# Two accumulators for a depthwise convolution, and its first tap on ScalarE, in a hybrid decoder trunk

## The chip, the cores and the metric

The kernel runs on one NeuronCore of a Trainium2 chip. The metric is the device time of one execution in microseconds; lower is better. Engines are named TensorE (PE in the profile), VectorE (DVE), ScalarE (ACT), GpSimd (POOL) and SyncE (SP), which issues most DMAs here.

## The reference, cut to what matters

One step of a two-layer decoder over a prompt of 1024 positions and 8 samples of 8 positions, all in float32 with 2048 features. Layer 0 is a Conformer convolution mixer, layer 1 attention over a window of 128.

```python
def conv_mixer(u, buf, w_in, conv_w, conv_b, ln_g, ln_b, w_out):
    z = u @ w_in
    a, b, gate = jnp.split(z, 3, axis=-1)
    c = a * jax.nn.sigmoid(b)
    full = jnp.concatenate([buf.astype(c.dtype), c], axis=1)
    y = lax.conv_general_dilated(      # depthwise, 31 taps
        full, conv_w[:, None, :].astype(c.dtype), window_strides=(1,), padding='VALID',
        dimension_numbers=('NWC', 'WIO', 'NWC'), feature_group_count=D_CONV)
    y = y + conv_b
    y = jax.nn.silu(layer_norm(y, ln_g, ln_b))
    out = (y * jax.nn.silu(gate)) @ w_out
    return out, full[:, -(CONV_WIDTH - 1):]
...
def swa_sample(q, k_all, v_all, qpos, kpos, sinks):
    ...
    o = jnp.einsum('bkgqj,bjkd->bqkgd', p.astype(v_all.dtype), v_all)
```

## The kernel before

Activations lie feature-major: 128 features on the partitions, the 1088 positions (1024 of the prompt, 64 of the samples) along the free axis, in 16 blocks of features. A float32 product is made of three matmuls in fp32r: high part times high part, high times rest, rest times high. The activations' parts are u_hi and u_lo, the weights' parts w_hi and w_lo. A weight tile makes 128 output features from 2048 inputs: 16 blocks times 3 chunks of positions times 3 matmuls, 144 matmuls. It comes in four quarters. Of each quarter SP loads w_raw, ScalarE rounds it to w_hi (`split_w`, L739) as soon as TensorE is through with the quarter of the tile before, and GpSimd makes the rest, w_lo (`rest_w`, L1021). There is one buffer for each quarter. TensorE's outputs go in turn to the PSUM tensors z_even and z_odd.

The convolution loop (`glu(j)` on each engine, j = 0 to 15) takes two tiles a turn. Tile 2j gives the sigmoid's input b in z_even, tile 2j+1 gives a in z_odd. VectorE multiplies z_odd by the sigmoid (`sig`) into cp, a row of 30 zeros and 1024 positions in SBUF, and into cs for the samples. Then it does the prompt's convolution: 31 taps, each over 1024 columns of cp shifted by one, summed in aux1, which is two banks of PSUM. After tap 15 it reads the next z_even (`read_z`, L1269). ScalarE copies the finished sum to y_st and squares it (`read_conv`, L767 to L771), stores y_st by DMA, and GpSimd adds y_st and y_sq to running sums for the layer norm (`add_y`, L1071, L1072). GpSimd does the samples' convolution itself (L1094 to L1106), over 4 samples at a time, in products and a tree of sums.

The order on ScalarE in one turn is: sigmoid; w_hi of quarters 0 to 2 of tile 2j+2; `read_conv(j - 1)`; w_hi of quarter 3; a wait for z_odd to be read; two DMA issues (state outputs); w_hi of the four quarters of tile 2j+3. The order on GpSimd is: the product of sig with the RMS factor (L1077); w_lo of the four quarters of tile 2j+2; `add_y(j - 1)`; w_lo of quarters 0 and 1 of tile 2j+3; the samples' convolution; w_lo of quarters 2 and 3. SP waits for the samples' result of the turn before (ys_ready), then loads the next state (L332) and after it the eight w_raw quarters (L311). TensorE asks only for w_lo and for z_even or z_odd to have been read.

After the loop TensorE does two gate tiles (32 and 33), then waits for the last `add_y` and sums over partitions for the layer norm (L564, L565); the norm's factors follow on VectorE and ScalarE.

In layer 1, four times (once a group of heads), `sample_values` multiplies the samples' attention weights by cached values (vc, 128 rows deep) and by new values (vn, 8 rows deep). Two halves p of the output's partitions and 8 samples give 16 places in z_even.

## Time and profile before

| | |
|---|---|
| median of 3 runs | 3223.34 us (3221.12 to 3225.04) |
| the profiled execution | 3221.12 us, its span 3219.5 us |
| TensorE busy | 3056.6 us, 95% |
| VectorE busy | 1417.9 us, 44% |
| ScalarE busy | 833.4 us, 26% |
| GpSimd busy | 1373.7 us, 43% |
| granted TensorE clock, mean | 0.98 of full speed |

The shares are means over all stages: in the convolution loop, from about 63 to 845 us, VectorE is busy for nine tenths of the time, later hardly at all. A busy TensorE is one with matmuls in flight, so its pace is better read from the count of matmuls in a stretch. In rows of the timeline the first number is the start in microseconds from the span's beginning, the second how long the instructions of the row took together, xN how many they are, and the bracket how long the engine was idle before and what ended that. One engine's next instruction can begin before the last one's recorded end.

### The profile page before, as it was taken

Reading aid. Unit: us, or ns where it says so; the run is one execution under the profiler, and the core shown is the slowest. Engines: PE = TensorE matmul, PEld = TensorE weight load, DVE = VectorE, ACT = ScalarE, POOL = GpSimd, SP = SyncE. Lnnn points to the kernel's source line nnn. Section 1 sums busy time; section 2 is a strip of 40 time slices with the busy share of each in tenths; the row PEclk is TensorE's granted clock in tenths of the full one; section 3 lists DMA queues with packets and bytes.
Section 4 is the critical chain, followed back from the end, with each engine's and each line's share of the span. In section 5 each row is a group of like instructions: output and inputs, shape, how many; then the busy total and the mean of one; then the engine's idle time right before and its main releaser. Section 6 shows DMA issues by size and latency. Waiting matters only on the chain.

```text
span 3219.5 us, 50442 instructions
## 1 busy us (share of the span) xinstructions
PE 3056.6 (95%) x19117; PEld 2948.4 (92%) x19117; DVE 1417.9 (44%) x1729; ACT 833.4 (26%) x1692; POOL 1373.7 (43%) x1153
## 2 busy tenths in 40 slices
PE   6999999999999999999778999999999999899995
PEld 6999999999899999999758998898899899799995
DVE  6888988989711131000280234334434433500043
ACT  5111111111212232222241223223222222422332
POOL 2555655655433334333352433333233333244475
PEclk9999999999999999999899999999999999899998
DMA  5122222222132252222372211111111211432386
GB/s 163 50 68 61 63 58 62 64 55 70 64 101 91 89 174 83 66 71 66 107 259 89 67 42 47 54 48 49 52 49 43 59 46 46 161 92 88 107 301 216
DMA packets 171676, 284.86 MB, mean 88 GB/s; under 512 B 62008, under 2 KB 72504, under 8 KB 171576
## 3 DMA queue, kind: packets, MB, share of 16 engines
q1 hardware_dynamic: 127328, 222.48, 23.1%
q10 hardware_dynamic: 41912, 52.32, 4.5%
q0 software_dynamic: 2352, 8.88, 0.7%
q8 instruction: 60, 0.98, 0.1%
q14 instruction: 24, 0.20, 0.0%
HBM read 218.44 MB, written 67.15 MB: 89 GB/s over the span
## 4 chain that ended last, share of the span: by engine, by line
PE 66%; DVE 13%; issue 7%; POOL 5%; ACT 4%; DMA 3%; SPq 0%; ACTq 0%; DVEq 0%; POOLq 0%
PE z_even L514 11%; PE z_even L515 11%; PE z_even L517 11%; PE z_odd L514 10%; PE z_odd L515 10%; PE z_odd L517 10%; POOL w_lo L1021 3%; DVE aux L1316 2%; DMA work<-conv_scratch 2%; ACT work L939 1%; DVE work L1414 1%; POOL work L1130 1%; DVE work L1417 1%; DVE work L1420 1%; DVE work L1392 1%
## 5 line engine op out<-in xcount | busy, mean ns | idle before, releaser
L1021 POOL TENSOR_TENSOR w_lo<-w_raw,w_hi 128x512 fp32r<-128x512 f32 x528 | 693.9, 1320 | 1486.4 <-ACT w_hi L739 1485.7
L514 PE MATMUL z_even<-u_hi,w_hi 128*128 128x364 f32 (+1 forms) x2784 | 926.8, 333 | 88.0 <-POOL u_lo L1182 33.3
L514 PE MATMUL z_odd<-u_hi,w_hi 128*128 128x364 f32 (+1 forms) x2784 | 930.0, 334 | 22.5 <-POOL w_lo L1021 22.5
L515 PE MATMUL z_even<-u_lo,w_hi 128*128 128x364 f32 (+1 forms) x2784 | 923.1, 332 | 0.0
L515 PE MATMUL z_odd<-u_lo,w_hi 128*128 128x364 f32 (+1 forms) x2784 | 915.8, 329 | 0.0
L739 ACT ACTIVATE w_hi<-w_raw 128x512 fp32r<-128x512 f32 x528 | 331.2, 630 | 1743.3 <-PE z_even L517 867.5
L1316 DVE SCALAR_TENSOR_TENSOR aux<-work,cols,aux 128x1024 f32<-128x1024 f32 x480 | 618.8, 1289 | 62.6 <-DVE aux L1316 4.1
L517 PE MATMUL z_even<-u_hi,w_lo 128*128 128x364 f32 (+1 forms) x2784 | 636.8, 330 | 0.0
L517 PE MATMUL z_odd<-u_hi,w_lo 128*128 128x364 f32 (+1 forms) x2784 | 631.9, 328 | 0.0
L514 PEld LDWEIGHTS z_even<-u_hi,w_hi 128*128 128x128 f32 x2784 | 531.4, 191 | 105.7 <-issue 34.7
L514 PEld LDWEIGHTS z_odd<-u_hi,w_hi 128*128 128x128 f32 x2784 | 525.5, 189 | 57.0 <-issue 42.1
L515 PEld LDWEIGHTS z_even<-u_lo,w_hi 128*128 128x128 f32 x2784 | 531.9, 191 | 0.4 <-issue 0.3
L515 PEld LDWEIGHTS z_odd<-u_lo,w_hi 128*128 128x128 f32 x2784 | 526.3, 189 | 0.1
L517 PEld LDWEIGHTS z_even<-u_hi,w_lo 128*128 128x128 f32 x2784 | 488.3, 190 | 0.0
L517 PEld LDWEIGHTS z_odd<-u_hi,w_lo 128*128 128x128 f32 x2784 | 483.6, 188 | 0.0
L1259 DVE TENSOR_SCALAR work<-z_even 128x364 f32<-128x364 f32 (+1 forms) x6 | 2.9, 530 | 658.3 <-PE z_even L542 658.3
L1269 DVE TENSOR_TENSOR work<-z_even,work 128x364 f32<-128x364 f32 (+1 forms) x126 | 59.5, 528 | 505.5 <-PE z_even L517 505.4
L1013 POOL TENSOR_TENSOR w_raw<-w_raw,cols 128x512 f32<-128x512 f32 x144 | 148.2, 1040 | 18.6 <-DMA branch_scratch<-work 18.6
L1130 POOL TENSOR_TENSOR work<-work 128x1088 f32<-128x1088 f32 x16 | 42.6, 2660 | 151.7 <-ACT work L803 139.0
L939 ACT ACTIVATE work<-work 128x128 f32<-128x128 f32 x272 | 104.9, 387 | 0.0
L1269 DVE TENSOR_TENSOR work<-z_odd,work 128x364 f32<-128x364 f32 (+1 forms) x78 | 36.9, 528 | 147.6 <-PE z_odd L517 147.4
L1102 POOL TENSOR_TENSOR work<-work 128x480 f32<-128x480 f32 (+3 forms) x128 | 90.3, 706 | 10.0
(145 smaller groups left out, 2070.5 us busy)
## 6 DMA issues: line engine op xcount, KB each, us to landing
w_raw<-in_w SPq DMA_DIRECT2D x528, 256.0 KB, 2.7
work<-in_x SPq DMA_DIRECT2D x32, 544.0 KB, 5.8
work<-branch_scratch SPq DMA_DIRECT2D x31, 544.0 KB, 5.3
conv_scratch<-work ACTq DMA_DIRECT2D x16, 544.0 KB, 2.8
work<-conv_scratch SPq DMA_DIRECT2D x16, 544.0 KB, 3.7
resid_scratch<-work ACTq DMA_DIRECT2D x16, 544.0 KB, 6.5
branch_scratch<-work ACTq DMA_DIRECT2D x16, 512.0 KB, 2.6
branch_scratch<-work POOLq DMA_DIRECT2D x15, 544.0 KB, 3.0
```

What stands on the lines that cost most here:

```text
L514: pe.matmul(o, w_hi[:, q, at:at + P], chunk(u_hi[:, k, :], c), start=(i == 0), stop=False)
L515: pe.matmul(o, w_hi[:, q, at:at + P], chunk(u_lo[:, k, :], c), start=False, stop=False)
L517: mm = pe.matmul(z[:, c, 0:CHUNKS[c][1]], w_lo[:, q, at:at + P], chunk(u_hi[:, k, :], c), start=False, stop=(i == KT - 1))
L739: act.activation(w_hi[:, q, :], w_raw[:, q, :], ACT.Copy).then_inc(w_hi_ready, 1)
L939: ins = act.activation(sc[u][:, i, :], sc[u][:, i, :], ACT.Exp, scale=HD ** -0.5, bias=st[:, 4 + i:5 + i], accum_out=st[:, 16 + i:17 + i])
L1013: pool.tensor_tensor(w_raw[:, q, :].rearrange("p (k c) -> p k c", k=4), w_raw[:, q, :].rearrange("p (k c) -> p k c", k=4), cols[:, gain + ...
L1021: pool.tensor_tensor(w_lo[:, q, :], w_raw[:, q, :], w_hi[:, q, :].bitcast(F32), ALU.subtract).then_inc(w_lo_ready, 1)
L1102: pool.tensor_tensor(pm[:, :, 0:m], pm[:, :, 0:m], pm[:, :, other:other + m], ALU.add).then_inc(pool_step, 1)
L1130: pool.tensor_tensor(s_st0, yb0[par], gg0[par], ALU.mult).then_inc(s_ready, 1)
L1269: ins = dve.tensor_tensor(chunk(out, c), z[:, c, 0:CHUNKS[c][1]], chunk(by, c), ALU.mult)
L1316: ins = dve.scalar_tensor_tensor(out=aux1, in0=cp[:, i:i + TP], scalar=cols[:, bass.ds(C_CW + j * CW + i, 1)], in1=aux1, op0=ALU.mult, op1 ...
L1392: dve.tensor_tensor(h_st[i % 4], h_st[i % 4], x_in[i % 3], ALU.add).then_inc(h_ready, 1)
```

## The change

Three edits. The taps: ScalarE now does tap 0, bias included, into aux1, in its order between the wait for z_odd's reading and the two DMA issues. VectorE does tap 1 as a product into a new SBUF row, odd_taps, and then taps 2 to 30: even ones are added in aux1 (PSUM), odd ones in odd_taps (SBUF). Each waits for the tap two before it instead of the one before. A last sum adds the two rows. Reading: the square is taken from aux1 instead of from the copy, and the semaphore conv_read goes. The samples' values: for each place the deep and the shallow matmul now follow each other as a closed pair, where before all 16 deep ones came first.

```diff
-        (r_a, sig, y_st, y_sq, acc_y, acc_y2, cp, cs_flat, ys, prod) = places(
-            T, T, T, T, T, T, TP + 32, SB * SEG, TS, 4 * SS * CW)
+        (r_a, sig, y_st, y_sq, acc_y, acc_y2, cp, cs_flat, ys, prod, odd_taps) = places(
+            T, T, T, T, T, T, TP + 32, SB * SEG, TS, 4 * SS * CW, TP)
...
-                for b in range(SB):
-                    for p in range(2):
-                        pe.matmul(out(p, b), vc[:, b, :], pp[:, 2 * p + b // 4, 32 * (b % 4):32 * (b % 4) + 32],
-                                  start=(b == 0), stop=False, skip_group_check=True)
-                for b in range(SB):
-                    for p in range(2):
-                        mm = pe.matmul(out(p, b), vn[0:SS, b, :],
-                                       pc[0:SS, 2 * p + b // 4, 32 * (b % 4):32 * (b % 4) + 32],
-                                       start=False, stop=(b == SB - 1), skip_group_check=True)
+                for i in range(4):
+                    p, bh = i // 2, i % 2
+                    for r in range(4):
+                        b = 4 * bh + r
+                        o = z_even[HD * p:HD * p + HD, 1, 32 * b:32 * b + 32]
+                        pe.matmul(o, vc[:, b, :], pp[:, i, 32 * r:32 * r + 32], start=True, stop=False)
+                        mm = pe.matmul(o, vn[0:SS, b, :], pc[0:SS, i, 32 * r:32 * r + 32], start=False, stop=True)
...
-                act.activation(y_st[:, 0:TP], aux1, ACT.Copy).then_inc(conv_read, 1)
+                act.activation(y_st[:, 0:TP], aux1, ACT.Copy)
                 act.activation(y_st[:, TP:T], ys, ACT.Identity, bias=bias)
-                act.wait_ge(conv_read, j + 1)
-                act.activation(y_sq[:, 0:TP], y_st[:, 0:TP], ACT.Square)
+                act.activation(y_sq[:, 0:TP], aux1, ACT.Square)
...
                 act.wait_ge(z_read, 2 * j + 2)
+                act.activation(aux1, cp[:, 0:TP], ACT.Identity, scale=cols[:, bass.ds(C_CW + j * CW, 1)],
+                               bias=cols[:, bass.ds(C_CB + j, 1)]).then_inc(tap0_ready, 1)
...
-                ge(dve, conv_read, j)
-                dve.tensor_scalar(aux1, cp[:, 0:TP], cols[:, bass.ds(C_CW + j * CW, 1)],
-                                  cols[:, bass.ds(C_CB + j, 1)], ALU.mult, ALU.add).then_inc(tap, 1)
-                for i in range(1, CW):
-                    dve.wait_ge(tap, (CW - 1) * j + i)
-                    ins = dve.scalar_tensor_tensor(out=aux1, in0=cp[:, i:i + TP],
-                                                   scalar=cols[:, bass.ds(C_CW + j * CW + i, 1)], in1=aux1,
-                                                   op0=ALU.mult, op1=ALU.add)
-                    if i < CW - 1:
-                        ins.then_inc(tap, 1)
-                    else:
-                        ins.then_inc(conv_ready, 1)
+                dve.tensor_scalar(odd_taps, cp[:, 1:1 + TP], cols[:, bass.ds(C_CW + j * CW + 1, 1)], None,
+                                  ALU.mult).then_inc(tap, 1)
+                dve.wait_ge(tap0_ready, j + 1)
+                for i in range(2, CW):
+                    if i > 2:
+                        dve.wait_ge(tap, (CW - 1) * j + i - 2)
+                    acc = odd_taps if i % 2 else aux1
+                    dve.scalar_tensor_tensor(out=acc, in0=cp[:, i:i + TP],
+                                             scalar=cols[:, bass.ds(C_CW + j * CW + i, 1)], in1=acc,
+                                             op0=ALU.mult, op1=ALU.add).then_inc(tap, 1)
                     if i == CW // 2 and nxt:
                         read_z(2 * j + 2, z_even, sig, r_a)
+                dve.wait_ge(tap, (CW - 1) * j + CW - 1)
+                dve.tensor_tensor(aux1, aux1, odd_taps, ALU.add).then_inc(conv_ready, 1)
```

## Rows read from the trace of the kernel before

In the first group the columns are the stretch, its length, then busy time and (in brackets) records of TensorE, its weight loads, VectorE, ScalarE and GpSimd, then granted clock, share of the DMA engines and GB/s. In rows of one line, three durations are minimum, median and maximum in nanoseconds.

**Rows 1.** Stretches: one in the convolution loop, one with VectorE silent.
```profile
600.00:700.00 100.00, 100.00 (x608) 100.00 (x607) 89.89 (x80) 17.86 (x27) 59.35 (x59) 1.00 0.21 59
...
1300.00:1500.00 200.00, 200.00 (x1213) 200.00 (x1212) 0.00 (x0) 41.49 (x82) 65.92 (x43) 1.00 0.21 69
```

**Rows 2.** Timeline, TensorE: tile 33 begins, and the sums behind the loop begin.
```profile
820.87 0.33 PE L514 MATMUL z_odd<-u_hi,w_hi 128*128 128x364 f32 x1
...
847.65 0.88 PE L564 MATMUL aux<-work,ones 128*128 128x364 f32 x2 [2.84 <-POOL work L1072]
```

**Rows 3.** Timeline, VectorE, 730 to 880 us.
```profile
750.02 0.54 DVE L1302 TENSOR_TENSOR work<-z_odd,work 128x364 f32<-128x364 f32 x1 [0.27 <-DVE aux L1316]
...
753.27 21.36 DVE L1316 SCALAR_TENSOR_TENSOR aux<-work,cols,aux 128x1024 f32<-128x1024 f32 x15
774.54 1.41 DVE L1269 TENSOR_TENSOR work<-z_even,work 128x364 f32<-128x364 f32 x3
...
797.47 0.54 DVE L1302 TENSOR_TENSOR work<-z_odd,work 128x364 f32<-128x364 f32 x1
...
800.38 39.72 DVE L1316 SCALAR_TENSOR_TENSOR aux<-work,cols,aux 128x1024 f32<-128x1024 f32 x30
```

**Rows 4.** One line, L1316, the taps on VectorE.
```profile
L1316 DVE SCALAR_TENSOR_TENSOR aux<-work,cols,aux x480: 1277/1289/1293, 86.6 to 838.8; 128x1024 f32<-128x1024 f32 x160
```

**Rows 5.** Timeline, ScalarE, 730 to 880 us.
```profile
749.94 1.03 ACT L767 ACTIVATE work<-aux 128x1024 f32<-128x1024 f32 x1 [5.55 <-DVE aux L1316]
...
753.01 0.63 ACT L739 ACTIVATE w_hi<-w_raw 128x512 fp32r<-128x512 f32 x1 [0.62 <-ACT work L771]
```

**Rows 6.** Timeline, GpSimd, 730 to 880 us.
```profile
778.39 2.55 POOL L1077 TENSOR_TENSOR work<-work 128x1088 f32<-128x1088 f32 x1
...
802.55 2.55 POOL L1071 TENSOR_TENSOR work<-work 128x1088 f32<-128x1088 f32 x1
...
809.88 1.30 POOL L1021 TENSOR_TENSOR w_lo<-w_raw,w_hi 128x512 fp32r<-128x512 f32 x1 [1.02 <-ACT w_hi L739]
811.13 2.61 POOL L1094 TENSOR_TENSOR work<-work,cols 128x248 f32<-128x248 f32 x4
...
823.41 2.55 POOL L1021 TENSOR_TENSOR w_lo<-w_raw,w_hi 128x512 fp32r<-128x512 f32 x2
```

**Rows 7.** Timeline, SP's queue, 745 to 800 us.
```profile
776.16 0.56 SPq L332 DMA_DIRECT2D work<-in_state  x1
```

**Rows 8.** Timeline, VectorE, 14 to 24 us: two SBUF inputs, GpSimd idle.
```profile
21.34 1.34 DVE L1281 SCALAR_TENSOR_TENSOR u_lo<-work,cols,u_hi 128x1088 fp32r<-128x1088 f32 x1
22.61 1.28 DVE L1288 TENSOR_TENSOR work<-work 128x1088 f32<-128x1088 f32 x1
23.81 1.34 DVE L1281 SCALAR_TENSOR_TENSOR u_lo<-work,cols,u_hi 128x1088 fp32r<-128x1088 f32 x1
```

**Rows 9.** Timelines of VectorE and GpSimd at three places where both run.
```profile
13.33 2.17 POOL L1021 TENSOR_TENSOR w_lo<-w_raw,w_hi 128x512 fp32r<-128x512 f32 x1 [1.33 <-ACT w_hi L739]
14.38 2.27 DVE L1281 SCALAR_TENSOR_TENSOR u_lo<-work,cols,u_hi 128x1088 fp32r<-128x1088 f32 x1
...
1212.03 9.61 DVE L1372 TENSOR_TENSOR u_lo<-work,u_hi 128x1088 fp32r<-128x1088 f32 x4 [2.18 <-ACT u_hi L828]
1213.60 9.17 POOL L1021 TENSOR_TENSOR w_lo<-w_raw,w_hi 128x512 fp32r<-128x512 f32 x4
...
1605.44 2.49 POOL L1182 TENSOR_TENSOR u_lo<-work,u_hi 128x1088 fp32r<-128x1088 f32 x1 [2.37 <-ACT u_hi L887]
1605.46 3.62 DVE L1392 TENSOR_TENSOR work<-work 128x1088 f32<-128x1088 f32 x1
```

**Rows 10.** One line, L1392, residual sums on VectorE.
```profile
L1392 DVE TENSOR_TENSOR work<-work x16: 1291/3620/3625, 1598.1 to 1668.6; 128x1088 f32<-128x1088 f32 x16
```

**Rows 11.** Timeline, TensorE, 2768.5 to 2774 us: one sample_values.
```profile
2768.30 1.13 PE L662 MATMUL z_even<-work 128*64 128x32 f32 x32 [0.23 <-DVE work L1436]
2769.35 1.12 PE L666 MATMUL z_even<-work 8*64 8x32 f32 x32
```

More of the change, by code:

```diff
@@ L225, in trunk_kernel @@
         hist_in = sem("hist_in")
-        conv_read = sem("conv_read")
+        tap0_ready = sem("tap0_ready")
         conv_ready = sem("conv_ready")
@@ L656, in sample_values @@
                 pe.sem_inc(pe_passed, 1)
-                def out(p, b):
-                    return z_even[HD * p:HD * p + HD, 1, 32 * b:32 * b + 32]
-                for b in range(SB):
-                    for p in range(2):
-                        pe.matmul(out(p, b), vc[:, b, :], pp[:, 2 * p + b // 4, 32 * (b % 4):32 * (b % 4) + 32],
-                                  start=(b == 0), stop=False, skip_group_check=True)
-                for b in range(SB):
-                    for p in range(2):
-                        mm = pe.matmul(out(p, b), vn[0:SS, b, :],
-                                       pc[0:SS, 2 * p + b // 4, 32 * (b % 4):32 * (b % 4) + 32],
-                                       start=False, stop=(b == SB - 1), skip_group_check=True)
+                for i in range(4):
[5 more added lines that the diff above has]
+                        mm = pe.matmul(o, vn[0:SS, b, :], pc[0:SS, i, 32 * r:32 * r + 32], start=False, stop=True)
                 mm.then_inc(pv_done, 1)
```

## The prediction

> **What bounds the kernel now.** I read the engines' shares first, then the stretches, then the chain of waits, and only then single instructions. The edit to the taps lies in the convolution loop, from about 63 to 845 us. There TensorE issues 608 matmuls in 100 us, and in a later stretch in which VectorE does nothing at all it issues 1213 in 200 us [rows 1]. The two rates are the same: in this loop TensorE is the bound, VectorE's work doesn't disturb it, and one turn of the loop, two weight tiles of 144 matmuls, takes 288 / 6.07 = 47.45 us. All times t below count from the moment TensorE starts tile 2j+2; for j = 15 that is one tile (23.7 us) before the row at 820.87 [rows 2], so 797.15.
>
> VectorE is nearly as long. It reads z_odd at 750.02 and again at 797.47, a period of 47.45 us without a hole [rows 3]. One tap has the next one 1.43 us behind it ((21.36 - 1.29) / 14), in the last convolution, which stands outside the loop, 1.325 us ((39.72 - 1.29) / 29). So 31 taps are 44 us, and the rest is the two reads of z. TensorE never waits for this inside the loop. It waits once, behind it: the last convolution ends at 840.1, its sums are added by 847.6, TensorE has been through since about 844.75, and loses 2.84 us [rows 2]. That is all that shorter taps can give back.
>
> GpSimd is the engine to watch. Per turn it makes 8 w_lo, 3 products or sums over 1088 columns, and the samples' convolution in its small steps, in a fixed order. The sample work starts at t = 14.0 (811.13), as the w_lo ahead of it must wait for ACT at t = 12.7, and w_lo of quarter 2 of tile 2j+3 is ready at 823.41 + 1.27, t = 27.5 [rows 6]. TensorE wants it half a tile into 2j+3, t = 23.7 + 11.9 = 35.6. Its slack is 8.1 us.
>
> **Part 1, the taps.** Removed: the chain of 30 taps of which each waits for the last. Put in its place: tap 0 on ScalarE, tap 1 as a product into SBUF, 29 taps in turn on two accumulators, and a sum at the end. VectorE still has 31 instructions of 1024 columns. Two neighbours no longer depend on each other. The nearest rows for this are a scalar_tensor_tensor whose neighbour is free: 1088 columns start to start in 22.61 - 21.34 = 1.27 us [rows 8], for 1024 columns 1.20. Bounds: 1.13 (the tensor_tensor beside it, 1.20 for 1088) and the 1.325 of the dependent taps. I take 1.20, the same operation.
>
> The Trainium skill has a rule against a gain here ("VectorE: DVE Perf Modes", The DRAIN you can't avoid): the next operation doesn't start until the pipe is empty, whether or not a semaphore stands between. By that the taps would stay at 1.3 us; the rows show 1.27 start to start for an instruction whose own duration is 1.34, so part of it does go.
>
> Without any disturbance a turn on VectorE is then: z_odd read from t = 0.3, tap 1 beside tap 0 on ScalarE, tap 2 at 3.3 (753.27 - 750.02 = 3.25, and ScalarE's 1.03 for 1024 columns [rows 5] behind the z_odd read at 1.8 gives 3.1). Fourteen taps end at 20.1. The read of z_even that stands there has to wait for TensorE until 24.0; it takes 1.4. Fifteen taps and the sum: 14 x 1.20 + 1.3 + 1.3 = 19.4, end at 44.8 of 47.45. VectorE would get 2.7 us of air.
>
> Now the price. The odd accumulator lies in SBUF, so tap 1 and the 14 odd taps work on SBUF alone, with two SBUF inputs for the 14. Every such instruction in this trace that meets a GpSimd instruction waits for it to end, and the other way round. L1392 takes 1.29 us alone and 3.62 us where a GpSimd sum of 2.49 us runs, so it waited 2.33; four VectorE differences and four w_lo (1.29 alone) that meet take 2.29 us a pair, each in turn; the scalar_tensor_tensor L1281 is at 2.27 instead of 1.34 beside a w_lo that itself takes 2.17 [rows 9, 10]. The old tap, with one input and its output in PSUM, doesn't: all 480 lie between 1277 and 1293 ns while GpSimd is 60% busy [rows 1, 4]. So the even taps are free, the odd ones not. One odd tap keeps GpSimd out for 2.29 - 1.15 = 1.1 to 1.2 us.
>
> Those rows show exclusion for a whole instruction. The Trainium skill says the same with its reason ("SBUF — State Buffer", SBUF: two separate sides): one read and write pair is shared by the two engines and held for the full instruction when VectorE has two SBUF inputs. What it adds is tap 1: a one-input product in a two-port mode would take the pair too. Nothing below rests on tap 1's own length.
>
> On VectorE: a GpSimd instruction of up to 1.2 us fits beside the even tap, so w_lo and the sample steps cost an odd tap 0.1 at most; the three of 2.5 us [rows 6] cost 1.3 each. Two of them fall ahead of the z_even read: 14 taps end at 20.1 + 2.6 + 0.4 = 23.1, still before 24.0, hidden. Behind it one, and some 0.5 of small ones: the turn ends at 44.8 + 1.8 = 46.6. Hidden, by 0.9 us.
>
> On GpSimd: the start of the sample work moves from t = 14.0 to 15.5 (one odd tap is in the way of w_lo, one more behind it, less what the idle microsecond there takes up), and between it and w_lo of quarter 2 six odd taps come in (11, 13, 15, then, after the pause for z_even, 17, 19, 21). Ready at 27.5 + 1.5 + 6 x 1.2 = 36.2 against 35.6: TensorE waits 0.6 us. Low end: 27.5 + 1.0 + 6 x 1.1 = 35.1, nothing. High end: 2.5 later and 8 taps, 39.6, a wait of 4.0. I take 0.6. It happens in turns 0 to 14, in turn 15 the wait behind the loop swallows it: 15 x 0.6 = 9.0 us.
>
> Who is late next: the samples' result comes some 8 us later, and SP's queue holds the state's load and all w_raw loads of the next two tiles behind it (it went at 776.16, t = 26.5 [rows 7]). From 34.5 they give a w_lo at 44.4, wanted at 47.45. Tap 0 stands in ScalarE's queue ahead of two DMA issues and of w_hi, which isn't wanted before t = 5.95 (6.0 with TensorE's quarter); it ends at 3.1. It also stands behind the reading of the convolution before, 2.8 us, and one w_hi (749.94 to 753.64 [rows 5]). If the convolution ends only at the turn's end, tap 2 comes at 5.2 instead of 3.3. With an end at 46.6 of a turn of 48.05 it doesn't.
>
> Behind the loop: the last convolution ends at t = 3.3 + 33.6 + 2.6 + 3.0 = 42.5 instead of 42.95, the wait there moves by 0.4 us.
>
> **Part 2, reading the convolution.** The square is taken from PSUM instead of from the copy, and a wait between two ScalarE instructions goes. 1.03 and 1.05 us stay as they are; Nothing: ScalarE's idle time covers it, 5.55 us ahead of this reading [rows 5]; without that cover it is 0.1 us a turn.
>
> **Part 3, the samples' values.** The same 64 matmul records per group, in another order: 2.2 us for 64, four groups [rows 11], so 8.7 us in all. Each loads its own weights before and after. Zero; if alternation of the deep and the shallow weight cost as much again, +8.7, and a gain can't pass 2.
>
> **Sum.** 9.0 - 0.4 + 0 + 0 = +8.6 us. The profiled execution took 3221.12 (span 3219.5), 2.2 under the median 3223.34; on the median it gives 3232.
>
> **Rivals.** (a) All is hidden. GpSimd's slack of 8.1 holds and the wait behind the loop shrinks by up to 2.84: 3220 to 3226, not slower. For it: the low end above is 35.1 against 35.6. Against it: half a microsecond decides, and each odd tap more is 1.2. (b) The loop closes on itself: w_lo late, the convolution ends at the turn's end, ScalarE's reading comes between it and tap 0, tap 2 at 5.2, the adds 3 us later, w_lo of quarter 2 at 38 and more. Then a turn costs 2 to 4 us more: 15 x 3 = 45, 3268. It decides from the point where the convolution ends after t = 45.5 or so in a turn of 47.45; my 46.6 in 48.05 leaves 1.5. (c) The overlap doesn't come (1.325 a tap): the turn is 3.6 us longer on VectorE, 50.2, and with it the loop: 15 x 2.8 = 42, 3265. Against it [rows 8]. (d) A tap with two SBUF inputs in fp32 runs at half rate: 14 x 1.07 = 15 us a turn, an end at 61.6 instead of 46.6, 15 x 14.1 = 212 us, 3435. The Trainium skill warns of that ("Vector Engine (DVE) Microarchitecture Reference", Points that are easy to get wrong). L1281 is such an instruction at 1.34 us for 1088 columns, which speaks against it here. (e) Faster by more than 0.2%: the wait of 2.84 isn't enough, TensorE itself would have to issue faster, and [rows 1] show no more speed with VectorE silent.
>
> **How the numbers follow.** Forecast, TensorE held 0.2 to 1.5 us a turn (3226 to 3246): 0.42, of which 0.13 below 3229.8. (a) 0.26, (b) 0.17, (c) 0.07, (d) 0.02, (e) 0.06. A measurement of this kernel tells about 0.2%, 6.4 us, from no change: same 0.26 + 0.13 = 0.39, slower 0.29 + 0.26 = 0.55, faster 0.06. Range 3217 to 3278: from (a)'s lower end with some spread to beyond (b)'s middle; the forecast's own is 3226 to 3246.
>
> **What would show it.** Taps about 1.20 us apart where GpSimd is idle (else (c)). Odd taps of 2 us and more beside GpSimd's sums, even ones unchanged. w_lo of 2 us and more in the loop; before, 1.30. In the loop a new wait of z_odd's matmuls for w_lo, some 15 times 0.6 us. The z_odd read of VectorE waiting for TensorE, not the reverse. If odd taps and GpSimd overlap freely, the argument is wrong as a whole and (a) holds; if TensorE's wait is 2 us or more a turn, the closing of the loop, (b), was underrated.

## The result: 2.3% slower, and the profile after

The changed kernel takes 3297.72 us (median of 4 runs, 3295.47 to 3302.31), the kernel before in the same comparison 3224.19 us (median of 4). The ratio is 1.0231 with a 95% interval of 1.0213 to 1.0249. The forecast was 3232 with a range to 3278. The profiled execution has a span of 3294.8 us, 75.3 more than before.

Two marks split the difference. The sums behind the loop began at 847.65 before [rows 2] and begin at 905.18 now, 57.5 us later. The last group of sample values began at 2768.30 [rows 11] and now at 2841.16, 72.9 later. So the loop costs 57.5. The first three groups of sample values and what lies around them cost 15.4, and 2.4 more come from the beginning of the fourth group to the end.

First the loop as a whole. The view is the table of stretches, its columns as in [rows 1].

```profile
600.00:700.00 100.00, 95.18 (x566) 94.58 (x565) 95.84 (x76) 17.26 (x26) 78.09 (x57) 0.98 0.19 51
...
474.00:480.00 6.00, 4.43 (x17) 4.43 (x18) 6.00 (x4) 1.26 (x2) 5.96 (x4) 0.72 0.62 177
...
624.00:636.00 12.00, 10.74 (x65) 10.44 (x64) 12.00 (x9) 1.90 (x3) 11.77 (x9) 1.00 0.33 98
```

TensorE issues 566 matmuls in the 100 us in which it issued 608 [rows 1]. GpSimd is busy for 78 us instead of 59, with a little less work in the stretch, VectorE for 96 instead of 90. One turn has become 51.35 us long; TensorE's own is 47.57 (two tiles of 23.78). The timeline of TensorE shows where it loses them, one turn from tile to tile:

```profile
437.78 0.33 PE L514 MATMUL z_even<-u_hi,w_hi 128*128 128x364 f32 x1
...
461.56 0.33 PE L514 MATMUL z_odd<-u_hi,w_hi 128*128 128x364 f32 x1
...
475.57 0.55 PE L514 MATMUL z_odd<-u_hi,w_hi 128*128 128x364 f32 x1 [1.95 <-POOL w_lo L1017]
...
489.12 0.33 PE L514 MATMUL z_even<-u_hi,w_hi 128*128 128x364 f32 x1
...
905.18 0.99 PE L564 MATMUL aux<-work,ones 128*128 128x364 f32 x2 [4.26 <-POOL work L1068]
```

The tile into z_even takes its 23.78 us. The one into z_odd takes 27.56: it waits 1.95 us for w_lo of quarter 2, the very wait that the prediction named, and after it the granted clock is down for a few microseconds (0.72 on the mean of 474 to 480, in the fence before), which costs the other 1.8. The sum of TensorE's waits in 60 to 905 us gives the total: 14 waits for w_lo, of which 13 lie in the loop and the last, 3.8 us, in tile 33 behind it. Before, the loop has no such wait.

```profile
PE z_odd L514 <- POOL w_lo L1017: 34.1, 14, 3.8
```

TensorE's wait isn't the cause, though, and neither is its clock. In the turn of VectorE from 593.8 to 645.3 us TensorE waits only 1.26 us and its clock stays at 1.00 (the row of 624 to 636), and that turn is 51.49 us long all the same. VectorE's timeline of the turn shown above (L1298 reads z_odd, L1307 is tap 1, L1314 the taps, L1265 reads z_even, L1320 is the last sum):

```profile
440.79 0.54 DVE L1298 TENSOR_TENSOR work<-z_odd,work 128x364 f32<-128x364 f32 x1
...
442.44 0.75 DVE L1307 TENSOR_SCALAR work<-work,cols 128x1024 f32<-128x1024 f32 x1 [0.17 <-DVE work L1303]
445.79 1.29 DVE L1314 SCALAR_TENSOR_TENSOR aux<-work,cols,aux 128x1024 f32<-128x1024 f32 x1 [2.59 <-ACT aux L778]
446.98 2.52 DVE L1314 SCALAR_TENSOR_TENSOR work<-work,cols 128x1024 f32<-128x1024 f32 x1
449.43 1.27 DVE L1314 SCALAR_TENSOR_TENSOR aux<-work,cols,aux 128x1024 f32<-128x1024 f32 x1
...
454.11 2.38 DVE L1314 SCALAR_TENSOR_TENSOR work<-work,cols 128x1024 f32<-128x1024 f32 x1
...
457.61 1.78 DVE L1314 SCALAR_TENSOR_TENSOR work<-work,cols 128x1024 f32<-128x1024 f32 x1
...
463.44 1.27 DVE L1314 SCALAR_TENSOR_TENSOR work<-work,cols 128x1024 f32<-128x1024 f32 x1
...
467.10 1.41 DVE L1265 TENSOR_TENSOR work<-z_even,work 128x364 f32<-128x364 f32 x3
...
477.71 3.59 DVE L1314 SCALAR_TENSOR_TENSOR work<-work,cols 128x1024 f32<-128x1024 f32 x1
...
490.81 1.23 DVE L1320 TENSOR_TENSOR aux<-aux,work 128x1024 f32<-128x1024 f32 x1
492.14 0.54 DVE L1298 TENSOR_TENSOR work<-z_odd,work 128x364 f32<-128x364 f32 x1
```

The read of z_odd, which used to start 0.4 to 0.5 us behind the end of its tile, starts 3.0 us behind it (440.79 against 437.78), and neither read has a wait for TensorE in its bracket. VectorE, with its waits for GpSimd in it, sets the turn; TensorE follows. An even tap is as short as ever (1.27), an odd one is 1.27 where GpSimd leaves it alone and 1.8, 2.4, 2.5 or 3.6 where it doesn't. The other turns of the trace look alike: from 183.9 to 748 us the waits of the odd taps are 9.0 to 9.1 us in each turn but one, where they are 8.0. Between the sum's end and tap 2 stands ScalarE, whose timeline shows the prediction's rival (b) step by step: reading, w_hi, tap 0.

```profile
440.88 1.03 ACT L762 ACTIVATE work<-aux 128x1024 f32<-128x1024 f32 x1 [8.22 <-DVE aux L1320]
...
442.04 1.02 ACT L764 ACTIVATE work<-aux 128x1024 f32<-128x1024 f32 x1
...
443.91 0.63 ACT L734 ACTIVATE w_hi<-w_raw 128x512 fp32r<-128x512 f32 x1 [0.62 <-PE z_even L517]
...
444.45 1.19 ACT L778 ACTIVATE aux<-work,cols 128x1024 f32<-128x1024 f32 x1
```

GpSimd can't start its row of w_lo, sums and samples before that w_hi either (it has been idle for 10 us), and then it meets one odd tap after the other. L1067 and L1068 are the running sums, L1090 and L1098 the samples, L1073 the product of sig:

```profile
444.62 1.30 POOL L1017 TENSOR_TENSOR w_lo<-w_raw,w_hi 128x512 fp32r<-128x512 f32 x1 [10.01 <-ACT w_hi L734]
445.88 2.55 POOL L1067 TENSOR_TENSOR work<-work 128x1088 f32<-128x1088 f32 x1
448.38 3.53 POOL L1068 TENSOR_TENSOR work<-work 128x1088 f32<-128x1088 f32 x1
451.87 3.53 POOL L1017 TENSOR_TENSOR w_lo<-w_raw,w_hi 128x512 fp32r<-128x512 f32 x2
455.37 4.56 POOL L1090 TENSOR_TENSOR work<-work,cols 128x248 f32<-128x248 f32 x4
...
465.41 3.59 POOL L1090 TENSOR_TENSOR work<-work,cols 128x248 f32<-128x248 f32 x4 [0.18 <-POOL work L1102]
...
474.25 3.49 POOL L1017 TENSOR_TENSOR w_lo<-w_raw,w_hi 128x512 fp32r<-128x512 f32 x2
477.70 2.52 POOL L1073 TENSOR_TENSOR work<-work 128x1088 f32<-128x1088 f32 x1
```

Four products of the samples take 4.56 us where they took 2.61 [rows 6]. The tap of 3.59 us at 477.71 asked 0.01 us after L1073 had begun and waited for all of it, as L1392 did in [rows 9]. The Trainium skill says the same ("SBUF — State Buffer", SBUF: two separate sides): whichever of the two instructions begins first keeps the other out for its whole length. The trace agrees, 3.59 against 1.27. An output in SBUF isn't enough for that: the read of z_even at 467.10 writes SBUF but has one input in PSUM, and it takes 1.41 us beside GpSimd's products of 465.41, as it does at 897.58 with GpSimd idle.

Last the sample values, TensorE's timeline of the first group (L662 deep, L663 shallow; compare [rows 11]):

```profile
2074.81 0.27 PE L662 MATMUL z_even<-work 128*64 128x32 f32 x2 [0.22 <-DVE work L1432]
...
2075.24 0.30 PE L662 MATMUL z_even<-work 128*64 128x32 f32 x2
2075.47 0.30 PE L663 MATMUL z_even<-work 8*64 8x32 f32 x2
2075.70 0.30 PE L662 MATMUL z_even<-work 128*64 128x32 f32 x2
...
2082.15 0.42 PE L663 MATMUL z_even<-work 8*64 8x32 f32 x2
```

Each of the 32 matmuls of a group leaves two records. Two records now take 0.23 us, 115 ns each, where 32 took 1.05 (33 ns each). From 2080 on they take 0.35: the clock stands at its lower level there (granted 0.50 in 2080 to 2090). This first group of 64 records takes some 8.5 us instead of 2.2, the other three take 9.4 to 9.9. That drop of the clock behind a group was there before as well (0.66 in 2018 to 2028); the longer group now reaches into it.

### The profile page after: what moved, and what is told of

It reads as the page before. It is cut to its first block, busy times and chain, and to the rows that moved or that the text cites. A ratio compares the mean times of both kernels' runs of the same rounds, so it can differ in the third digit from the quotient of the medians.

```text
span 3294.8 us, 50429 instructions
## 1 busy us (share of the span) xinstructions
PE 3107.7 (94%) x19117; PEld 2987.6 (91%) x19117; DVE 1503.7 (46%) x1729; ACT 850.9 (26%) x1708; POOL 1551.4 (47%) x1153
## 4 chain that ended last, share of the span: by engine, by line
PE 47%; POOL 16%; issue 15%; DVE 13%; ACT 4%; DMA 4%; SPq 0%; POOLq 0%; ACTq 0%; DVEq 0%
PE z_even L514 8%; PE z_even L515 8%; PE z_even L517 8%; PE z_odd L514 7%; PE z_odd L515 7%; PE z_odd L517 6%; POOL w_lo L1017 6%; POOL work L1098 3%; POOL work L1090 3%; DMA work<-conv_scratch 2%; ACT work L935 1%; DVE work L1410 1%; DVE work L1413 1%; POOL work L1126 1%; DMA work<-out_scratch 1%
## 5 line engine op out<-in xcount | busy, mean ns | idle before, releaser
L1017 POOL TENSOR_TENSOR w_lo<-w_raw,w_hi 128x512 fp32r<-128x512 f32 x528 | 748.4, 1426 | 1368.6 <-ACT w_hi L734 1368.0
L514 PE MATMUL z_odd<-u_hi,w_hi 128*128 128x364 f32 (+1 forms) x2784 | 940.8, 338 | 53.5 <-POOL w_lo L1017 53.5
L515 PE MATMUL z_odd<-u_lo,w_hi 128*128 128x364 f32 (+1 forms) x2784 | 925.3, 332 | 0.0
L514 PEld LDWEIGHTS z_odd<-u_hi,w_hi 128*128 128x128 f32 x2784 | 532.8, 191 | 91.9 <-POOL w_lo L1017 49.7
L515 PEld LDWEIGHTS z_odd<-u_lo,w_hi 128*128 128x128 f32 x2784 | 533.7, 192 | 0.1
L1314 DVE SCALAR_TENSOR_TENSOR work<-work,cols 128x1024 f32<-128x1024 f32 x224 | 421.4, 1881 | 0.0
L1314 DVE SCALAR_TENSOR_TENSOR aux<-work,cols,aux 128x1024 f32<-128x1024 f32 x240 | 306.6, 1277 | 38.1 <-ACT aux L778 38.0
L1265 DVE TENSOR_TENSOR work<-z_even,work 128x364 f32<-128x364 f32 (+1 forms) x126 | 59.4, 526 | 495.9 <-PE z_even L517 495.8
L1098 POOL TENSOR_TENSOR work<-work 128x480 f32<-128x480 f32 (+3 forms) x128 | 152.4, 1191 | 10.0
L1090 POOL TENSOR_TENSOR work<-work,cols 128x248 f32<-128x248 f32 x128 | 130.3, 1049 | 2.9 <-POOL work L1102 2.9
```

The source lines that it names most:

```text
L514: pe.matmul(o, w_hi[:, q, at:at + P], chunk(u_hi[:, k, :], c), start=(i == 0), stop=False)
L515: pe.matmul(o, w_hi[:, q, at:at + P], chunk(u_lo[:, k, :], c), start=False, stop=False)
L1017: pool.tensor_tensor(w_lo[:, q, :], w_raw[:, q, :], w_hi[:, q, :].bitcast(F32), ALU.subtract).then_inc(w_lo_ready, 1)
L1090: ins = pool.tensor_tensor(pr[:, b], win, cols[:, bass.ds(C_CW + j * CW, CW)].unsqueeze(1).to_broadcast([P, SS, CW]), ALU.mult)
L1098: pool.tensor_tensor(pm[:, :, 0:m], pm[:, :, 0:m], pm[:, :, other:other + m], ALU.add).then_inc(pool_step, 1)
L1265: ins = dve.tensor_tensor(chunk(out, c), z[:, c, 0:CHUNKS[c][1]], chunk(by, c), ALU.mult)
```

## The experiments

**The theories.** L: taps with two SBUF inputs and GpSimd keep each other out, and these waits make VectorE's turn longer than TensorE's. Its rival C: it is the way over ScalarE, tap 0 behind the reading of the convolution, and the SBUF row is innocent. Within L, later, G: the turn is closed over GpSimd's two running sums; and S: all of GpSimd's work counts, the small steps too. For the sample values: the alternation of deep and shallow weights, the halves of the output, or a matmul that follows into the place just written.

Thirteen kernels, each compared with the kernel before on the same chip (medians there 3221.8 to 3224.9 us). "Turn" is the mean period of the z_odd reads between about 230 and 800 us, "odd tap" the mean length of a tap into SBUF in 100 to 800 us.

| kernel | us | ratio, 95% interval | turn | odd tap |
|---|---|---|---|---|
| taps alone | 3279.32 | 1.0172, 1.0155 to 1.0189 | 51.2 | 1901 ns |
| sample values alone | 3241.31 | 1.0057, 1.004 to 1.0074 | | |
| halves in PSUM, tap 0 on ScalarE | 3222.83 | 0.9996, 0.9986 to 1.0006 | 47.6 | none |
| one accumulator, in SBUF | 3463.49 | 1.0744, 1.0726 to 1.0763 | 62.8 | 1822 ns (all) |
| GpSimd's sums in quarters | 3239.84 | 1.0051, 1.0033 to 1.0068 | 48.2 | 1540 ns |
| tap 0 on VectorE | 3281.02 | 1.0172, 1.0155 to 1.0189 | 51.3 | 1970 ns |
| without the sums | 3234.72 | 1.0035, 1.0022 to 1.0047 | 48.5 | 1728 ns |
| without the samples | 3222.68 | 0.9998, 0.9988 to 1.0008 | 47.6 | 1598 ns |
| without the sums, tap 0 on VectorE | 3216.56 | 0.9988, 0.9977 to 0.9999 | 47.6 | 1677 ns |
| last convolution only | 3227.01 | 1.0011, 1.0001 to 1.0021 | 47.6 | |
| halves in PSUM | 3222.14 | 1.0003, 0.9994 to 1.0013 | | none |
| values two apart | 3228.53 | 1.0023, 1.0013 to 1.0032 | | |
| values half after half | 3226.85 | 1.002, 1.0009 to 1.0032 | | |

**The parts by themselves.** The edit of the taps (with that of the reading) without that of the sample values, and the other way round. The second one is the kernel before with this:

```diff
-                for b in range(SB):
-                    for p in range(2):
-                        pe.matmul(out(p, b), vc[:, b, :], ...
...
+                for i in range(4):
...
+                        pe.matmul(o, vc[:, b, :], pp[:, i, 32 * r:32 * r + 32], start=True, stop=False)
+                        mm = pe.matmul(o, vn[0:SS, b, :], pc[0:SS, i, 32 * r:32 * r + 32], start=False, stop=True)
```

> The change without its third edit (the samples' values in their old order). In the changed kernel the sums behind the loop begin 57.5 us later than before and the rest of the lateness arises in the four sample_values. If both readings hold, this kernel takes 3224 + 57 = 3281 us, turns of 51.35 us as in the changed kernel. If the loop's loss and the later one were one thing (a shift that drags the rest along), it would take the changed kernel's 3298.

> The kernel before with the third edit alone. Theory V, each shallow matmul waits for the deep one into the same place: 64 records of 115 ns instead of 34, four groups, part of it hidden behind DMAs: 3224 + 16 = 3240 us. My prediction's view, nothing: 3224. If lateness from the loop had caused the loss there: 3224 too.

They are 56 and 18 us over the median of the kernel before beside them (3222.90), the change 74 over its own. The two parts don't touch each other, so they are taken one by one below.

**SBUF or ScalarE?** The change does two things to the taps: it puts the odd ones into SBUF and tap 0 into ScalarE's queue. This kernel keeps the second and drops the first: the taps go as two halves of 512 columns, both in PSUM, tap 0 on ScalarE and the square from PSUM as in the change.

```diff
                 for i in range(1, CW):
+                    for h in range(2):
+                        if i > 1:
+                            dve.wait_ge(tap, 60 * j + 2 * i + h - 3)
+                        dve.scalar_tensor_tensor(out=aux1[:, 512 * h:512 * h + 512],
+                                                 in0=cp[:, i + 512 * h:i + 512 * h + 512],
...
```

> As the change, tap 0 on ScalarE and the square from PSUM, but taps 1 to 30 all in PSUM, each as two halves of 512 columns, so neighbours don't depend on each other and no tap has two SBUF inputs. Old order of the values. Theory L (the shared access of VectorE and GpSimd makes the loss): no tap waits for GpSimd, 60 halves of 0.66 us, the turn stays at TensorE's 47.45, 3220 to 3226 us. Theory C (the way from the convolution's end over ScalarE to tap 0 makes the loss by itself): still 2 to 4 us a turn, 3255 to 3285 us.

The stretches of its loop:

```profile
300.00:800.00 500.00, 500.00 (x3028) 500.00 (x3028) 445.29 (x703) 104.26 (x150) 301.14 (x298) 1.00 0.22 63
```

TensorE never stops, GpSimd is at 60 us in 100 as before, and VectorE waits 2.9 us a turn for z_odd (43.7 us in 15 turns). Tap 0 on ScalarE and the edit of the reading cost nothing where VectorE has air. The SBUF row it is.

**Twice the suspected cost.** The kernel before, its one chained accumulator in SBUF: 30 taps with two SBUF inputs in place of 14.

```diff
-                    ins = dve.scalar_tensor_tensor(out=aux1, in0=cp[:, i:i + TP],
+                    ins = dve.scalar_tensor_tensor(out=acc_sb, in0=cp[:, i:i + TP],
...
```

> The kernel before, one accumulator, but in SBUF instead of PSUM: 30 taps a turn with two SBUF inputs instead of 14. Theory L, taps with two SBUF inputs and GpSimd take turns: every tap can be made to wait, the line of both engines together is 44 + 27 us and not all of it can overlap, the turn is 58 to 68 us, 3380 to 3540 us. If something else in the two accumulators costs (their number, the tap of ScalarE, the last sum), it is within 1% of the kernel before.

30 taps wait 30 x (1.82 - 1.28) = 16.4 us in a turn; the turn grows from 47.6 to 62.8, by 15.3.

**Shorter instructions of GpSimd.** The taps alone, and each of GpSimd's three instructions of 1088 columns in four of 272:

```diff
-                pool.tensor_tensor(acc_y, acc_y, y_st, ALU.add)
-                pool.tensor_tensor(acc_y2, acc_y2, y_sq, ALU.add).then_inc(y_added, 1)
+                for a, b in ((acc_y, y_st), (acc_y2, y_sq)):
+                    for h in range(4):
+                        s = slice(272 * h, 272 * h + 272)
+                        ins = pool.tensor_tensor(a[:, s], a[:, s], b[:, s], ALU.add)
...
```

> The change without its third edit, and GpSimd's three instructions of 1088 columns in a turn are each four of 272 columns (0.64 us). Theory L: an odd tap waits for the whole GpSimd instruction in its way, so short ones take off up to 1.2 to 2.3 us for each of the three. If the wait of VectorE sets the turn, it falls by 3 to 4 us to 47.5 to 48.5, 3230 to 3240 us. If GpSimd's lateness sets it (it waits for more odd taps now, between shorter instructions), the turn stays at 51 or grows: 3281 and more.

40 us of the 57 come back with not one column of work less. A quarter of a sum fits beside an even tap, and the odd taps beside the sums are 1.33 to 1.48 us long. The turns alternate between 48.9 and 47.6 us. What is left of the loss in the loop isn't VectorE's: in the long turns VectorE waits 1.6 us for z_odd, and TensorE waits 1.0 us for the same quarter of w_lo, so there it is GpSimd that is late.

**Tap 0 back on VectorE.** If ScalarE's 2.6 us at the turn's beginning is a term of the turn, taking it out should give 1.3 of it back.

```diff
-                act.activation(aux1, cp[:, 0:TP], ACT.Identity, scale=cols[:, bass.ds(C_CW + j * CW, 1)],
-                               bias=cols[:, bass.ds(C_CB + j, 1)]).then_inc(tap0_ready, 1)
...
+                dve.tensor_scalar(aux1, cp[:, 0:TP], cols[:, bass.ds(C_CW + j * CW, 1)],
+                                  cols[:, bass.ds(C_CB + j, 1)], ALU.mult, ALU.add).then_inc(conv_read, 1)
```

> The change with two accumulators, but tap 0 on VectorE again, behind tap 1 and after ScalarE's reading; old order of the values. Theory L with the closed loop: the odd taps wait as long, about 8.5 us a turn, but the end of the convolution and tap 2 are 3.8 us apart instead of 5.1, so a turn takes 50.0 instead of 51.35: 3224 + 15 x 2.6 = 3262 us. Theory C alone: back to 3224. If GpSimd's own lateness sets the turn: no change, 3281.

It gave nothing back. VectorE's timeline of a turn (L1314 tap 0, L1322 the taps) and GpSimd's:

```profile
442.36 1.34 DVE L1314 TENSOR_SCALAR aux<-work,cols 128x1024 f32<-128x1024 f32 x1
443.86 1.29 DVE L1322 SCALAR_TENSOR_TENSOR aux<-work,cols,aux 128x1024 f32<-128x1024 f32 x1 [0.15 <-DVE aux L1314]
445.06 3.09 DVE L1322 SCALAR_TENSOR_TENSOR work<-work,cols 128x1024 f32<-128x1024 f32 x1
```

```profile
444.53 2.53 POOL L1071 TENSOR_TENSOR work<-work 128x1088 f32<-128x1088 f32 x1
447.02 3.53 POOL L1072 TENSOR_TENSOR work<-work 128x1088 f32<-128x1088 f32 x1
```

Tap 2 comes a microsecond earlier behind the read of z_odd (3.8 instead of 5.0 us), and tap 3 then waits for L1071 to end. The mean odd tap grew from 1901 to 1970 ns: the air was turned into a wait. From this alone I took GpSimd's two sums to be what the turn closes over, and made the next pair.

**GpSimd's work taken away, one kind at a time.** The first leaves out the running sums (so the layer norm's statistics aren't computed), the second the samples' convolution (its result is zero).

```diff
-                pool.tensor_tensor(acc_y, acc_y, y_st, ALU.add)
-                pool.tensor_tensor(acc_y2, acc_y2, y_sq, ALU.add).then_inc(y_added, 1)
+                pool.sem_inc(y_added, 1)
```

> As the taps alone (3279 us), and GpSimd leaves out the layer norm's running sums of y and of its square (the statistics of the layer norm are then those of the memset, the rest is computed). Theory G, the turn is closed over GpSimd's two sums (conv end, ScalarE's reading, w_hi, w_lo, the two sums, tap 3): the turn falls from 51.4 to 47.5 to 48.5 us, no tap near 3.6 us but the one that meets sig times r, 3225 to 3240 us. Rival S, it is the many small sample steps and w_lo that fill GpSimd's line: the turn stays above 50 us, 3260 or more.

> As the taps alone (3279 us), and GpSimd leaves out the samples' convolution (its result is zero, the rest is computed). Theory G: the two sums and sig times r still cost the taps 2.5 us each, the turn falls by no more than the 2 us that small steps add, to 49 to 50 us, 3240 to 3260, and the waits of TensorE for w_lo in the loop shrink to almost nothing, as VectorE alone is then the bound. Rival S: the turn falls to 47.5, 3225 or less.

The first came as theory G said. The second didn't: that theory has 3240 to 3260 and the loop without the samples runs at TensorE's pace. Rival S missed too, on the first kernel, for which it has 3260 or more. So neither kind of work is the cause by itself: all of it counts, and the sums are not special. The groups of instructions of VectorE in 100 to 800 us say what is (line, engine, operation, shapes, count, then busy us and mean ns of one, then idle time ahead and its releaser). The taps alone:

```profile
L1319 DVE SCALAR_TENSOR_TENSOR work<-work,cols 128x1024 f32<-128x1024 f32 x191 | 363.0, 1901 | 0.0
```

Without the sums:

```profile
L1318 DVE SCALAR_TENSOR_TENSOR work<-work,cols 128x1024 f32<-128x1024 f32 x201 | 347.4, 1728 | 0.0
L1318 DVE SCALAR_TENSOR_TENSOR aux<-work,cols,aux 128x1024 f32<-128x1024 f32 x215 | 274.6, 1277 | 36.0 <-ACT aux L783 36.0
```

Without the samples:

```profile
L1296 DVE SCALAR_TENSOR_TENSOR work<-work,cols 128x1024 f32<-128x1024 f32 x205 | 327.7, 1598 | 0.0
L1296 DVE SCALAR_TENSOR_TENSOR aux<-work,cols,aux 128x1024 f32<-128x1024 f32 x220 | 281.1, 1278 | 12.2 <-ACT aux L783 12.2
```

and, of the same kernel, VectorE's timeline from one read of z_odd to the next:

```profile
463.88 0.54 DVE L1280 TENSOR_TENSOR work<-z_odd,work 128x364 f32<-128x364 f32 x1 [1.89 <-PE z_odd L517]
...
487.35 1.42 DVE L1247 TENSOR_TENSOR work<-z_even,work 128x364 f32<-128x364 f32 x3 [0.46 <-PE z_even L517]
...
511.45 0.54 DVE L1280 TENSOR_TENSOR work<-z_odd,work 128x364 f32<-128x364 f32 x1 [1.89 <-PE z_odd L517]
```

An undisturbed odd tap is 1.27 us. So 14 of them wait 8.8 us a turn with all of GpSimd's work, 6.4 without the sums, 4.6 without the samples. Without the samples VectorE waits for TensorE, 1.89 us at z_odd and 0.46 at z_even in a turn of 47.57. Its own turn is then 47.57 - 1.89 - 0.46 - 4.6 = 40.6 us, with 0.8 of waiting for tap 0 in it. So 7.0 us of waits a turn are free, and 8.8 are not.

**Does the loop close on itself?** Without the sums 40.6 + 6.4 = 47.0 would fit into 47.57, yet the turn is 48.5. The difference in the rows is the wait for ScalarE's tap 0: 36.0 us over 14 turns, 2.6 each, against 0.8. Rival (b) said so: an end of the convolution at the turn's end puts ScalarE's reading ahead of tap 0. This kernel joins the two edits, without the sums and tap 0 on VectorE.

> The taps alone, without GpSimd's running sums, and tap 0 on VectorE. Without the sums VectorE's turn is 48.45 us, of which 6.4 are waits of odd taps and 2.4 the wait for ScalarE's tap 0. If the closing over ScalarE's tap 0 adds the last microsecond, the wait of 2.4 goes, tap 0 costs 1.2 in its place, and the turn falls to 47.3 to 47.6 us, TensorE's own, with 3222 to 3228 us. If GpSimd's instructions simply fill the time that is won, as they did with the sums in place, the turn stays near 48.4 us and the time near 3235 us.

The turn falls to 47.57, TensorE's own; the time to 3216.56 us, with less work than the reference asks for. That is 5 us under the forecast of 3222, and 3 of them lie behind the loop, where the wait of 2.84 us for the last sums [rows 2] is gone with the sums. The odd taps wait 5.7 us a turn. The closing is real, 1.8 us a turn (2.6 - 0.8), where the time isn't filled by GpSimd again.

**The last convolution alone.** The kernel before, with two accumulators only behind the loop, where VectorE's chain is what TensorE waits for:

```diff
+                if not nxt:
+                    dve.tensor_scalar(odd_taps, cp[:, 1:1 + TP], cols[:, bass.ds(C_CW + j * CW + 1, 1)], None,
+                                      ALU.mult).then_inc(tap, 1)
+                    for i in range(2, CW):
...
```

> The kernel before, with two accumulators only in the last convolution, outside the loop, where no sums of GpSimd follow; tap 0 stays on VectorE. The turns of the loop stay at 47.45 us. The last convolution's taps stand 1.2 instead of 1.33 us apart, so its end comes up to 3 us earlier and the wait behind the loop (2.84 us) shrinks: 3220.5 to 3223.5 against 3224, at the edge of what can be told. If GpSimd's steps meet the odd taps there too, no change.

It misses to the slow side: 0.1%, with an interval that just leaves out no change. From the read of z_odd to the last sum's end it takes 46.2 us (797.57 to 843.78), where the chained taps took 42.6 (797.47 to 840.1). The wait behind the loop is 4.7 us instead of 2.84 [rows 2]. The odd taps of this one convolution wait 6.9 us, so without them, by this sum, it would have taken 39.3 us, 3.3 less than the chained one. So the waits eat the gain even in the one place without a next turn. None of the versions run with an SBUF accumulator beats the kernel before at its full work.

**Halves in PSUM.** The same pair of independent chains on the kernel before, and all of it in PSUM.

> The kernel before with each tap as two halves of 512 columns in PSUM, tap 0 on VectorE. 62 halves of 0.66 us are 41 us instead of 44, VectorE gets air, TensorE stays the bound: 3221 to 3225 us, no measurable change. If halves cost their fixed part in full (0.53 + 0.22 = 0.75 us), the turn becomes 50 us and the kernel 3265.

No change. Shorter taps are worth nothing here, as TensorE sets the turn.

**Why a record of the sample values costs 115 ns.** Before, two neighbouring matmuls write different halves p of the partitions, and all 16 deep ones come first, so that the shallow matmul comes 16 matmuls behind the deep one of its place. The change alters three things: neighbours write the same half, the shallow one follows directly into the place just written, and deep and shallow weights alternate. Two kernels take these apart. In the first the halves still alternate, the shallow matmul comes two matmuls behind its deep one, and the weights change between deep and shallow at every second matmul. In the second one half is done after the other, in each half eight deep matmuls and then eight shallow ones.

```diff
                 for b in range(SB):
                     for p in range(2):
-                        pe.matmul(out(p, b), vc[:, b, :], ... start=(b == 0), stop=False, skip_group_check=True)
-                for b in range(SB):
+                        pe.matmul(out(p, b), vc[:, b, :], ... start=True, stop=False, skip_group_check=True)
                     for p in range(2):
...
```

> The kernel before with the samples' values in the order deep p=0, deep p=1, shallow p=0, shallow p=1 for each sample. If what costs is that a matmul follows directly the one into its own place, one other between them takes half or more away: 3224 + 4 to 8 us. If what costs is the change between a deep and a shallow weight, half of these remain too, 8 us; if it is the order of the output halves, 3224.

> The kernel before with all places of one output half first (8 deep, then 8 shallow), then the other half. No matmul follows one into its own place; the weights change between deep and shallow twice. If matmuls into different halves of the output partitions run beside each other and into the same half don't, this costs like the change, 3240. If only the same place costs, 3224.

They are 5.8 and 4.1 us over the kernel before beside them. These times decide little: the first fits the forecast for the place (4 to 8 us) and isn't far from that for the weights (8), the second lies between its own two. The records decide. TensorE's timelines, a piece of the first group in each of the two kernels:

```profile
2014.38 0.31 PE L663 MATMUL z_even<-work 128*64 128x32 f32 x4 [0.23 <-DVE work L1436]
2014.61 0.30 PE L666 MATMUL z_even<-work 8*64 8x32 f32 x4
2014.85 0.31 PE L663 MATMUL z_even<-work 128*64 128x32 f32 x4
2015.09 0.30 PE L666 MATMUL z_even<-work 8*64 8x32 f32 x4
```

```profile
2012.80 1.11 PE L666 MATMUL z_even<-work 8*64 8x32 f32 x16
2013.85 1.12 PE L663 MATMUL z_even<-work 128*64 128x32 f32 x16
2014.89 1.11 PE L666 MATMUL z_even<-work 8*64 8x32 f32 x16
```

Start to start, four records take 0.235 us in the first, 59 ns each, and 16 take 1.05 (1.04) in the second, 65 ns each. These means mix two kinds of steps, and the rows can part them. One record is 0.22 us long (mean 223 ns deep and 219 shallow, in the kernel before). A row's length less 0.22 is the time of the steps inside the row; the rest of the way to the next row's start is the one step from deep to shallow or back.

| kernel | one step inside a row | the step from deep to shallow or back |
|---|---|---|
| before [rows 11] | (1.13 - 0.22) / 31 = 29 ns | 1.05 - 0.91 = 0.14 us |
| halves alternate, weights change at every second matmul | (0.31 - 0.22) / 3 = 30 ns | 0.24 - 0.09 = 0.15 us |
| half after half | (1.11 - 0.22) / 15 = 59 ns | 1.05 - 0.89 = 0.16 us |
| the change | 0.30 - 0.22 = 80 ns | 0.23 - 0.08 = 0.15 us |

So two things cost. Neighbours in the same half come every 59 ns instead of 29. And a step between deep and shallow takes about 0.15 us in all four kernels. The place written plays no part in that: the step is as long when the shallow matmul goes into the place just written (2075.24 to 2075.47), two matmuls behind it (2014.38 to 2014.61) or eight behind it (2013.85 to 2014.89), and as long when a deep matmul goes into a place that nothing of the group has written yet (2075.47 to 2075.70). What in the change from 128 rows to 8 costs, the weights' rows or those of the other operand, no run takes apart. For the halves the Trainium skill ("TensorEngine Tiling (Array Packing)", When to Use Tiling) states that weights 64 columns wide leave room for two matmuls side by side in the array. The runs agree, 29 against 59 ns.

A place has four records: 4 x 29 ns = 0.12 us before, 2 x 0.08 + 2 x 0.15 = 0.46 in the change. Of the 0.34 more, the same half makes 0.12, and the rest, 0.22, comes with the two changes of weights. In a group of 16 places that is 5.5 us, 1.9 and 3.6, by this estimate. The forecast of 3240 for the values alone came true, as it used the 115 ns read from the trace, but its reason, the place, did not. Of the 18 us measured there, the groups' spacing shows 4.6 a group (255.5 us instead of 250.9). The groups themselves are 6.3 to 7.6 us longer than before (8.5 to 9.8 against 2.2): more than the 5.5, as their end runs at the lower clock, and a part of it is hidden, as the idle time behind the first group shrinks from 4.93 to 1.75 us.

## Why the prediction was wrong

**What held.** The two rates of TensorE and the place of the loss (w_lo of quarter 2 of tile 2j+3) are as foretold. Even taps at 1.27 us and free of GpSimd, neighbours 1.19 us apart (1.20 forecast), mutual exclusion for whole instructions: all seen. VectorE's turn without waits was forecast as 44.5 from the read of z_odd with 3.9 of idle time before z_even in it, 40.6 net, and the run without the samples gives 40.6. TensorE was to want w_lo of quarter 2 at t = 35.6 and wants it at 475.57 - 1.95 - 437.78 = 35.8; (b) has it at 38 and more, and it comes at 37.8. Only tap 2 is later than in (b), at t = 8.0 instead of 5.2, as the read of z_odd is itself 3 us late. Part 2 costs nothing. Rival (c) falls with the spacing, and (d) with the odd tap's 1.27 us when it is alone.

**The step that failed in the loop** is the sentence "a GpSimd instruction of up to 1.2 us fits beside the even tap, so w_lo and the sample steps cost an odd tap 0.1 at most; the three of 2.5 us [rows 6] cost 1.3 each", and with it the 4.8 us of waits (2.6 + 0.4 ahead of z_even, 1.8 behind). Measured in the turn shown: 4.6 ahead and 4.4 behind; on the mean 8.8. Small instructions cost as well: without the sums the waits are still 6.4, of which the one long product left explains 2.3. A w_lo that was held up by an odd tap runs beside the even one, the next w_lo follows it at once, and the next odd tap has just missed its chance (454.11: 2.38 us, 1.1 of them waiting). I had priced each meeting as if the two engines took turns neatly. And a long instruction costs 1.1 to 2.3, not 1.3, as the odd tap can ask just as it begins (477.71).

**What follows from it** was foreseen, but not its odds. 40.6 + 8.8 = 49.4 us is over 47.57 even without any closing: "Hidden, by 0.9 us" is a miss of sign. From there rival (b) takes over, at 0.17 in the prediction: the convolution's end passes the turn's end, ScalarE's reading comes between, 1.8 us more. 49.4 + 1.8 = 51.2, and 51.3 is measured. (b) was priced at 3 us a turn, 45 us, 3268. Read on VectorE, the last z_odd is read at 850.1 instead of 797.5 [rows 3], 52.6 us later: fifteen turns with 3.5 each on the mean, 3.8 in most and less in the first two. From there to the sums behind the loop it is 4.9 us longer than before, which makes the 57.5. That last part fails the prediction too: its last convolution was to end 0.4 us earlier, with 2.6 us of waits in it; the odd taps there wait 6.8, and TensorE's wait behind the loop grew from 2.84 to 4.26. The bound between hidden and closed was named ("my 46.6 in 48.05 leaves 1.5"), and a term put together from three places of the trace was 4 us off.

**The second step that failed** is part 3, "Each loads its own weights before and after. Zero", with +8.7 as its bound. Measured alone it is +18, in the change 17. The alternation of the deep and the shallow weight, which the bound was for, is a real cost and was sized too small: two changes a place cost 3.6 us a group by the estimate above, 14 in four groups. And the prediction didn't ask about the halves of the output at all: 1.9 us a group, 8 in four. A part of these 22 us is hidden. Rows 11 hold one change from deep to shallow, and its price could have been read there: 1.05 us from row to row, of which 31 steps inside take 0.91. They hold no two neighbouring matmuls in the same half. With the loop alone the time is 3279, just beyond the range; with both it is 20 us beyond.

What stays open: how many of the small instructions' meetings come from pairs and how many from the samples' steps was read from one turn and not counted over all. And what it is in a change between weights of 128 and of 8 rows that takes 0.15 us was not taken apart.

## What to carry to other kernels

Before a row moves from PSUM to SBUF on VectorE, ask whether GpSimd runs beside it: two SBUF inputs cost a wait at every meeting, on both engines, and a mean of 0.6 us an odd tap here, against a gain of 0.13 to 0.24 us a tap. Where an engine is 90% busy in a loop, compare the sum of its own work and the worst waits, not the expected ones, with the turn, and price the closed state next to the open one, since the step between them is a jump (1.8 us here). For small matmuls, the order is a cost of its own: alternate the halves of the output's partitions, and do all deep matmuls before all shallow ones, so that the weights change between the two kinds as seldom as possible.

## What the runs showed of the hardware that I had not expected

- The records of small matmuls (weights of 64 columns, 32 columns moving) start every 29 ns if the output half alternates and every 59 ns in one half. A step between weights of 128 rows and of 8 rows takes about 0.15 us, whichever place it writes.
- A product of 1024 columns from SBUF to SBUF with one input (tap 1) takes 0.75 us. Tap 0 on VectorE, which also adds the bias and writes PSUM, takes 1.34; which of the two differences costs was not taken apart.
- Cutting GpSimd's instructions of 1088 columns into quarters gave 40 us of 57 back, though GpSimd issued nine instructions more a turn.
- The kernel without the sums and with tap 0 on VectorE has the same two-accumulator loop at full TensorE pace: GpSimd's load decides, not the form of the taps.
